# VectorE clears the key tile early, constant rows travel with the gate rows, and GpSimd adds the output stage's shift

## What was changed

- VectorE clears KZ as well as QZ before its first modulation sum, eight memsets more; the weights that lay in KZ now stream into VA and WA. VA's ones are written by GpSimd after block 0's scale and shift, no longer by VectorE.
- The six fixed-row memsets of GpSimd are gone. The small tile SPL, whose transposition gives the F rows, holds nine columns per head, (1, 1, 1, F parts, -1, -1, -1); rows 0 to 5 go to QZ and rows 3 to 8 to KZ. So one ScalarE copy of 72 rows takes the place of two of 24 with different signs, and it and the transposition come one projection earlier.
- The 16 row transfers keep their number, with six rows each. TensorE waits for the four of heads 0 and 1 before the first score, and for the other twelve before head 2. The copied rows lie in BCE, where the reciprocals go, so VectorE waits for all sixteen before its first reciprocal.
- The squares of the norm lie in the part of BIGA that block 3 will fill.
- In the output stage GpSimd adds the shift on all sixteen tiles.

```diff
-                WB = [KZ[:, i * 1024:(i + 1) * 1024] for i in range(16)]
+                WB = [VA[:, i * 1024:(i + 1) * 1024] for i in range(12)] + [WA[i][:] for i in range(4)]
-                    SQ = sbt(phW, "sqA", 4096, BF16)
+                    SQ = AP(BIGA, 16384, 3 * 512, [[2048, 8], [1, 512]])
-                ROWS = PTA[:, 0:2048]
+                ROWS = BCE[:].bitcast(BF16)
-                def pool_fixed_rows():
-                    n = 0
-                    for parity in range(2):
-                        pa = 64 - parity * 64
-                        for t, p0, cnt, v in ((KZF, pa, 64, 0.0), (KZF, pa, 3, BF16_ONE_PAIR), (QZF, pa + 32, 3, BF16_ONE_PAIR)):
...
                     pool.wait_ge(s_modps, 16)
-                    pool.wait_ge(s_zero, 9)
-                    pool_fixed_rows()
+                    pool.wait_ge(s_h, 8)
+                    pool.memset(VAF[:, :, 32:64], BF16_ONE_PAIR).then_inc(s_ones, 1)
...
-                    sp.wait_ge(s_kz, 6)
-                    sp.wait_ge(s_qz, 32)
+                    sp.wait_ge(s_zero, 18)
+                    sp.wait_ge(s_rows, 1)
                     for h in range(8):
                         pa = 64 - (h % 2) * 64
-                        if h == 0:
-                            sp.wait_ge(s_rows, 2)
-                        sp.dma_start(out=QZ[pa:pa + 3, h * 2048:(h + 1) * 2048], in_=ROWS[3 * h:3 * h + 3, :]).then_inc(s_aug, 16)
-                        sp.dma_start(out=KZ[pa + 32:pa + 35, h * 2048:(h + 1) * 2048],
-                                     in_=ROWS[32 + 3 * h:35 + 3 * h, :]).then_inc(s_aug, 16)
+                        sp.dma_start(out=QZ[pa:pa + 6, h * 2048:(h + 1) * 2048],
+                                     in_=ROWS[9 * h:9 * h + 6, :]).then_inc(s_aug[h // 2 > 0], 16)
+                        sp.dma_start(out=KZ[pa:pa + 6, h * 2048:(h + 1) * 2048],
+                                     in_=ROWS[9 * h + 3:9 * h + 9, :]).then_inc(s_aug[h // 2 > 0], 16)
...
-                            if blk == 3 and s == 7:
+                            if blk == 3 and s == 6:
                                 pe_rows()
...
-                    pe.wait_ge(s_aug, 256)
+                    pe.wait_ge(s_aug[0], 64)
...
+                    if g == 40:
+                        pe.wait_ge(s_aug[1], 192)
...
-                        for ch in range(2, 4):
-                            act_q(blk, ch)
+                        act_q(blk, 2)
+                        if blk == 3:
+                            act.wait_ge(s_rowps, 1)
+                            act.wait_ge(s_xn, 32)
+                            act.activation(ROWS[0:72, :], ROWPS[0:72, :], AF.Copy).then_inc(s_rows, 1)
+                        act_q(blk, 3)
...
-                            act.activation(ROWS[0:24, :], ROWPS[0:24, :], AF.Copy, scale=-1.0).then_inc(s_rows, 1)
-                            act.activation(ROWS[32:56, :], ROWPS[0:24, :], AF.Copy).then_inc(s_rows, 1)
...
-                    dve.memset(AP(VA, NVA, 64, [[192, 64], [1, 64]]), 1.0).then_inc(s_zero, 1)
+                    for hq in range(8):
+                        dve.memset(KZF[:, hq * 1024:(hq + 1) * 1024], 0.0).then_inc(s_zero, 1)
+                    spl = SPL[:].rearrange("p (n l) -> p n l", l=9)
+                    dve.memset(spl[:, :, 0:3], 1.0).then_inc(s_zero, 1)
+                    dve.memset(spl[:, :, 6:9], -1.0).then_inc(s_zero, 1)
...
+                        if b == 0:
+                            dve.wait_ge(s_aug[0], 64)
+                            dve.wait_ge(s_aug[1], 192)
                         dve.reciprocal(RD[b % 2][p0:p0 + 64, :], ob[64 - p0:128 - p0, :]).then_inc(s_rd, 1)
...
-                    for t in range(0, 16, 2):
+                    for t in range(16):
                         pool.wait_ge(s_h0, t + 1)
                         if t >= 3:
                             pool.wait_ge(s_tp, t - 2)
                         pool.tensor_tensor(HB[t % 3][:], H0[t % 2][:], BC[2][:], ALU.add).then_inc(s_hbp, 1)
...
-                            if u >= 2 and u % 2 == 0:
-                                dve.wait_ge(s_hbp, u // 2)
+                            if u >= 2:
+                                dve.wait_ge(s_hbp, u - 1)
                             dve.scalar_tensor_tensor(H0[u % 2][:], X1[u % 3][:], SS[:, 48 + u: 49 + u], BC[1][:], ALU.mult,
                                                      ALU.mult).then_inc(s_h0, 1)
-                            if u % 2 == 1:
-                                dve.wait_ge(s_h0, u + 1)
-                                if u >= 3:
-                                    dve.wait_ge(s_tp, u - 2)
-                                dve.tensor_tensor(HB[u % 3][:], H0[u % 2][:], BC[2][:], ALU.add).then_inc(s_hbd, 1)
```

More of the change, by code:

```diff
@@ L174, in build_nc @@
                 R1 = GT[:, 0:128]
-                SPL = sbt(ph, "SPL", 384, BF16)
+                SPL = sbt(ph, "SPL", 16 * 72, BF16)
                 KZ = sbt(ph, "KZ", 8 * 2048, BF16)
@@ L189, in build_nc @@
                 s_zero = sem("dve_qz_zero")
-                s_kz = sem("pool_kz_fixed_rows")
+                s_ones = sem("pool_va_ones")
                 s_rowps = sem("pe_cs_rows")
                 s_rows = sem("act_cs_rows")
-                s_aug = sem("dma_cs_rows")
+                s_aug = [sem(f"dma_cs_rows{i}") for i in range(2)]
                 s_qps = sem("pe_q")
@@ L245, in build_nc @@
                 RD = [BCE[:, i * 512:(i + 1) * 512] for i in range(2)]
-                ROWS = PTA[:, 0:2048]
+                ROWS = BCE[:].bitcast(BF16)
                 PT = [PTA[:, i * 1024:(i + 1) * 1024] for i in range(3)]
                 KZF = KZ[:].bitcast(F32)
-                QZF = QZ[:].bitcast(F32)
-                def heads4(t, p0, n, parity):
-                    return t[p0:p0 + n, :].rearrange("p (c l) -> p c l", l=2048)[:, :, parity * 1024:(parity + 1) * 1024]
-                def pool_fixed_rows():
-                    n = 0
-                    for parity in range(2):
-                        pa = 64 - parity * 64
-                        for t, p0, cnt, v in ((KZF, pa, 64, 0.0), (KZF, pa, 3, BF16_ONE_PAIR), (QZF, pa + 32, 3, BF16_ONE_PAIR)):
[L259 to L262, removed]
+                VAF = VA[:].bitcast(F32).rearrange("p (n l) -> p n l", l=96)
                 def pool_f():
@@ L318, in pe_ssum @@
                     for kc in range(8):
-                        i = pe.matmul(PS[4 + blk % 2], onesD[:, :], SQ[:, kc * 512:(kc + 1) * 512],
+                        i = pe.matmul(PS[4 + blk % 2], onesD[:, :], hblk(kc, 3),
                                       start=(kc == 0), stop=(kc == 7))
@@ L408, in pe_rows @@
                     for tt in range(16):
-                        i = pe.matmul(ROWPS[0:24, tt * 128:(tt + 1) * 128], SPL[:, tt * 24:(tt + 1) * 24], ident_b,
+                        i = pe.matmul(ROWPS[0:72, tt * 128:(tt + 1) * 128], SPL[:, tt * 72:(tt + 1) * 72], ident_b,
                                       is_transpose=True)
@@ L443, in act_square @@
                         act.wait_ge(s_ssum, blk)
-                    act.activation(SQ[:, 0:4096], XB[blk % 2], AF.Square).then_inc(s_sq, 1)
+                    act.activation(SQ, XB[blk % 2].rearrange("p (c l) -> p c l", l=512), AF.Square).then_inc(s_sq, 1)
                 def act_rstd(blk):
@@ L482, in act_f @@
                             act_square(1)
-                        for ch in range(2, 4):
-                            act_q(blk, ch)
+                        act_q(blk, 2)
[4 more added lines that the diff above has]
+                        act_q(blk, 3)
                         if blk == 0:
                             act_rstd(1)
-                        if blk == 3:
-                            act.wait_ge(s_rowps, 1)
-                            act.activation(ROWS[0:24, :], ROWPS[0:24, :], AF.Copy, scale=-1.0).then_inc(s_rows, 1)
-                            act.activation(ROWS[32:56, :], ROWPS[0:24, :], AF.Copy).then_inc(s_rows, 1)
                         for tt in range(blk * 4, blk * 4 + 4):
                             act.wait_ge(s_vps, tt + 1)
+                            if tt == 0:
+                                act.wait_ge(s_ones, 1)
                             act.activation(AP(VA, NVA, tt * 768, [[192, 4], [128, 2], [1, 64]]),
@@ L539, in dve_gates2 @@
                     r1 = R1.rearrange("p (t h) -> p t h", h=8)
-                    hi, mid, lo = [AP(SPL, 384, r, [[24, 16], [3, 8]]) for r in range(3)]
+                    hi, mid, lo = [AP(SPL, 1152, 3 + r, [[72, 16], [9, 8]]) for r in range(3)]
                     dve.wait_ge(s_g, 20)
@@ L1163, in build_nc @@
                 s_hbp = sem("pool_hb")
-                s_hbd = sem("dve_hb")
                 s_tp = sem("pe_htrans")
@@ L1194, in pe_htrans @@
                 def pe_htrans(t):
[L1195 to L1198, removed]
+                    pe.wait_ge(s_hbp, t + 1)
                     if t >= 2:
@@ L1289, in pool_u @@
```

(2 more changed lines are left out.)

## What the kernel has to compute

```python
mod = jax.nn.silu(c) @ w_ada[l] + b_ada[l]
sh1, sc1, gt1, sh2, sc2, gt2 = [m[:, None, :] for m in jnp.split(mod, N_MOD, axis=-1)]
h = rmsnorm(x, g_pre_mix[l]) * (1.0 + sc1) + sh1
z = h @ w_in[l]                      # (2048 x 1024) @ (1024 x IN_COLS) per core
fq, fk, fv, ff, mq, mk, mv, mi, mf, mo = jnp.split(z, cuts, axis=-1)
...
# fox_attention, per head, causal:
F = jnp.cumsum(log_f.astype(jnp.float32), axis=-1)
s = q @ k.T * dh ** -0.5 + F[q, None] - F[None, k]
o = softmax(where(causal, s, -inf)) @ v
...
mix = jnp.concatenate([fox_o, mlstm_o], axis=-1) @ w_out[l]
x = x + gt1 * rmsnorm(mix, g_post_mix[l])
h = rmsnorm(x, g_pre_ffn[l]) * (1.0 + sc2) + sh2      # input of the FFN
```

## Baseline

| what | value |
|---|---|
| median of three runs | 1087.96 us |
| the profiled execution | 1084.06 us, span of its slowest core 1082.5 us |
| TensorE, VectorE, ScalarE, GpSimd busy | 86%, 65%, 49%, 28% |
| share of the chain that ended last | TensorE 71%, VectorE 11%, issue 8%, ScalarE 5%, DMA 3% |
| first wada weights to the last landed | 1.63 to about 36 us |
| VectorE's memsets of QZ, and of VA | from 4.05 us, 0.91 us each; 13.29 us, 3.47 us |
| first VectorE normalisation of block 0 | 33.01 us |
| ScalarE's two copies of the F rows | 151.68 and 153.57 us, 1.87 us each |
| output stage, one pair of tiles | 10.0 us on VectorE |

### Its profile

How to read it: one execution, slowest core, us unless ns; L and a number is a source line. 1 busy time by engine, 2 the same in 40 slices (tenths; PEclk the granted TensorE clock), 3 DMA queues, 4 the chain that set the end, 5 groups by cost and what they waited for, 6 DMA issues and landing times.

```text
span 1082.5 us, 15227 instructions; the slowest of 8 cores (1075.4 to 1082.5 us)
## 1 busy us (share of the span) xinstructions
PE 925.7 (86%) x5140; PEld 441.4 (41%) x5237; DVE 700.0 (65%) x739; ACT 528.0 (49%) x722; POOL 299.8 (28%) x280
## 2 busy tenths in 40 slices
PE   1279986999888967987687599999999999999997
PEld 0134443544333434435343244444444444444443
DVE  4758544788866767768499777777777777232222
ACT  1034445888684555546478554444444444311111
POOL 5520000110002454348022134444444443100000
PEclk9679997999998988989799799999999999999999
DMA  9955005667231600204577134444522220143331
GB/s 184 176 157 127 2 5 81 96 92 127 1 1 30 127 11 2 40 1 79 118 243 223 78 49 78 79 78 79 78 40 39 39 39 12 59 156 117 117 115 61
DMA packets 40170, 87.52 MB, mean 81 GB/s; under 512 B 7792, under 2 KB 8048, under 8 KB 39840
## 3 DMA queue, kind: packets, MB, share of 16 engines
q0 software_dynamic: 21456, 41.59, 24.6%
q1 hardware_dynamic: 18640, 44.95, 14.8%
HBM read 111.12 MB, written 16.79 MB: 118 GB/s over the span
## 4 chain that ended last, share of the span: by engine, by line
PE 71%; DVE 11%; issue 8%; ACT 5%; DMA 3%; SPq 1%; POOL 1%; DVEq 0%; another core or an unknown queue 0%; ACTq 0%; POOLq 0%
PE ps L1317 28%; PE ps L1393 14%; PE ps L420 6%; PE ps L799 6%; PE ps L344 5%; PE ps L435 4%; ACT sb_ptf L497 3%; DMA sb_KZ<-wada 3%; PE ps L811 2%; DVE sb_BIGA L506 2%; DVE sb_x1C L1253 2%; DVE sb_Ym L1093 1%; PE ps L1215 1%; PE ps L352 1%; DVE sb_h0C L1263 1%
## 5 line engine op out<-in xcount | busy, mean ns | idle before, releaser
L1317 PE MATMUL ps<-sb_BIGA,sb_AR 128*128 128x512 bf16 x1380 | 304.0, 380 | 1.5
L1350 DVE SCALAR_TENSOR_TENSOR sb_AR<-ps,sb_smalls,sb_AR 128x1024 f32<-128x1024 f32 (+2 forms) x176 | 225.7, 1283 | 84.8 <-ACT sb_AR L1326 75.7
L1317 PEld LDWEIGHTS ps<-sb_BIGA,sb_AR 128*128 128x128 bf16 x1408 | 138.1, 98 | 166.9 <-issue 1.9
L1326 ACT ACTIVATE sb_AR<-ps,sb_smalls 128x1024 f32<-128x1024 f32 x88 | 106.0, 1204 | 158.5 <-PE ps L1317 158.5
L497 ACT ACTIVATE sb_ptf<-ps 128x1024 bf16<-128x1024 f32 (+2 forms) x160 | 134.3, 894 | 37.8 <-PE ps L424 16.7
L1393 PE MATMUL ps<-sb_wd,sb_G 128*128 128x512 bf16 x690 | 151.4, 379 | 0.7
L609 DVE RECIPROCAL sb_BCE<-ps 64x512 f32<-64x512 f32 x32 | 107.4, 3355 | 50.6 <-PE ps L435 44.7
L1304 POOL TENSOR_TENSOR sb_G<-sb_AR 128x2048 bf16<-128x2048 f32 x22 | 99.7, 4530 | 70.4 <-DVE sb_AR L1350 70.4
L420 PE MATMUL ps<-sb_AR,sb_KZ 128*128 128x512 bf16 (+3 forms) x311 | 89.6, 357 | 26.5 <-DMA sb_KZ<-sb_ptf 12.7
L1393 PEld LDWEIGHTS ps<-sb_wd,sb_G 128*128 128x128 bf16 x704 | 68.9, 98 | 83.1
L1429 DVE SCALAR_TENSOR_TENSOR sb_BIGA<-ps,sb_ssE,sb_BCE 128x1024 f32<-128x1024 f32 x16 | 20.5, 1284 | 109.8 <-ACT sb_ssE L1422 109.8
(11 more groups left out here) (169 smaller groups left out, 1174.1 us busy)
## 6 DMA issues: line engine op xcount, KB each, us to landing
sb_AR<-wup POOLq DMA_DIRECT2D x44, 256.0 KB, 3.7
sb_OT<-xT SPq DMA_DIRECT2D x4, 2048.0 KB, 16.2
sb_wa<-wada POOLq DMA_DIRECT2D x32, 256.0 KB, 3.7
sb_xtC<-x SPq DMA_DIRECT2D x16, 512.0 KB, 4.6
x1s<-sb_x1C SPq DMA_DIRECT2D x16, 512.0 KB, 5.3
sb_BIGA<-x1s SPq DMA_DIRECT2D x16, 512.0 KB, 4.9
out<-sb_BIGA SPq DMA_DIRECT2D x16, 512.0 KB, 2.9
sb_FW<-wfm POOLq DMA_DIRECT2D x24, 256.0 KB, 7.5
```

Source lines behind the costliest of these rows:

```text
L1317: ii = pe.matmul(PS[4 * (w % 2) + blk], W[w % 4][:, kc * 128:(kc + 1) * 128], hblk(kc, blk), start=(kc == 0), stop=(kc == 7))
L1326: act.activation(ACC[w % 3][:, hf * 1024:(hf + 1) * 1024], PSALL[:, o + hf * 1024: o + (hf + 1) * 1024], AF.Identity, bias=smalls[:, C_FCB ...
L1350: dve.scalar_tensor_tensor(ACC[w % 3][:, lo:hi], PSALL[:, o + lo - sh: o + hi - sh], smalls[:, C_FCW + ch * 3 + tap: C_FCW + ch * 3 + tap ...
```

## Expected

TensorE was taken as the limit except at the start, before attention and in the output stage, where VectorE sets the pace; 14 + 11 + 2 = 27 us off 1088.0 gave 1061 us, range 1055 to 1068.

## On the chip

The kernel now needs 1.7% less time.

The changed kernel takes 1070.24 us, the median of four runs (1068.39 to 1071.56), against 1087.95 us for the kernel before. The ratio is 0.9834, with a 95% interval of 0.9813 to 0.9855: faster by 17.7 us or 1.7%, clear of the noise but under 2%, where 27 us or 2.5% were forecast with a range that ended at 1068. The profiled execution took 1069.09 us.

A forecast was written before the change was run, and what follows sets the result against it.

The forecast's parts named there:

- sending the rows some 3 us earlier: Before attention: earlier row transfers, with four sufficing for heads 0 and 1, start scores about 160 instead of 171.09, minus 11 us.
- only 3 of the 17 us at the start lost to the stream: At the start: part of the 17 us is lost as projection weights and second input block stream until about 62.
- term of 14 us: At the start: the eight scale-and-shift operations shrink from 21.91 to about 5 us; after streaming losses, minus 14 us.
- VectorE's longer clearing: At the start: VectorE's extra memsets end near 22 us, before the input is needed at 33, so cost nothing.
- The way to a slower kernel: At the start: longer clearing holds back GpSimd's weight-transfer issues, modulation comes late, near 1092 us; chance of slower 0.02.
- The output stage: Output stage: one VectorE add fewer, one more stretched residual add per pair; 2.9 us less 1.1, so minus 2 us.

## Review

### Why the prediction was wrong in size

**The main cause of the gain: the first score waits for the four row transfers of heads 0 and 1 and no longer for all sixteen.** The prediction gave 11 us to this wait and to sending the rows some 3 us earlier, as scores beginning about 160 instead of 171. TensorE's wait before the first score fell from 12.73 to 0.94 us. From the first v product to the first score took 91.2 us before and 81.5 after, on the mean of the cores: 9.7 us. With TensorE made to wait for all sixteen row transfers again, and nothing else altered, it waited 10.0 us, the first score came at 163.8 instead of 154.3, where it came in a variant of the same session that left this wait alone, and attention behind it was no shorter (162.4 us, against 162.9 in that variant and 162.2 in the changed kernel profiled again). So the gain is kept in full, and it is over half of the 17.7 us that the change brought. With all sixteen awaited, the stretch from the first v product to the first score took 91.1 us, as before the change: sending the rows earlier brought nothing by itself. They were sent 2.3 us earlier after the first v product, not 3; but from the first v product to the last took 80.1 us instead of 78.8, 0.8 of it in the first block's v products, which follow a long wait at a lowered clock (7.88 us against 7.07), and issuing the sixteen took 12.1 us instead of 11.4. This part missed by 1.3 us.

**The step that failed: only 3 of the 17 us at the start lost to the stream.** The prediction said that the scale-and-shift operations, freed from GpSimd's memsets, would give 17 us, and that only 3 of them would be lost to weights and input that were still streaming. This term of 14 us measured 4.4: it alone is 9.6 us short, and the whole gain fell 9.3 us short. The first half held: eight operations took 3.74 us instead of 21.91. The second did not: the first v product came 4.4 us earlier, not 14 (78.0 to 73.6). The next thing that the path needs is the second input block, and it landed at 65.1 us before and at 66.4 after. Before, two slacks lay behind that landing, hidden by the slow operations: the squares began 5.7 us later, at 70.8, and lay finished for 1.8 us, until TensorE took up their sum at 76.2. With the block landing when it did, those 7.5 us are all that an earlier TensorE could win. Of them went 1.3 because the block came later and 1.6 because the sum of the squares, at a lowered clock after the wait, took 3.55 us instead of 1.89. That leaves 4.6 against the 4.4 measured. A wait of 13.06 us for the squares took the place of the old waits. The prediction had the stream end at about 62 us and put a guess of 3 us on it, instead of asking which transfer the following step waits for, and what lies behind its landing: 3.6 us of squares, then 3.6 us of their sum.

That the stream sets this is shown, not only read. With the v weights sent only after the second block had landed, that block came at 58.0 us, and the v products then waited 5.7 us for their weights. With the v weights left out altogether, the block landed at 59.1 instead of 65.5 and the first v product came at 66.3 instead of 72.7, and the kernel took 1059.26 us against 1063.74. With the third block held until the second had landed, nothing moved: landing 65.5, first v product 72.7, as in the changed kernel profiled again. So it was not the third block's earlier transfer that ate the gain. What made the second block land 1.3 us later in the first profile (0.4 in the second) is not shown.

Of queues the Trainium skill, "DMA: Bandwidth & Descriptors", section "Queues, rings and completion order", says that each transfer engine takes turns between its queues, a packet at a time. The trace agrees that they move together: from 42 to 62 us GpSimd's queue moved 2.54 MB of weights and SyncE's 1.20 MB of input, 187 GB/s in all, and from 60 to 70 us, with the weights in, the rate was 313 GB/s.

**VectorE's longer clearing cost next to nothing, as forecast.** Its memsets ended at 22 us, the modulation sums caught up by 24, and block 0's first normalisation began at 33.28 against 33.01. The way to a slower kernel, weights held back by the clearing, did not come: GpSimd's issues took 8.73 us where they had taken 8.65.

**The output stage gave what was forecast.** 2 us were predicted from one VectorE add less and one more stretched add per pair of tiles; a pair went from 10.0 to 9.66 us, 2.7 over eight pairs, and the stage from 91.4 to 89.4 us, and to 89.0 in the second profile. No run took this part back by itself, so its share is read from the profiles. An add of VectorE with both inputs in SBUF takes 1.23 us alone and 2.27 where GpSimd's add overlaps it, ending 1.08 us after GpSimd's. The Trainium skill, "SBUF — State Buffer", section "SBUF: two separate sides", calls the pair of ports that the two engines share an exclusive lock, held for a whole instruction. The traces agree, at the start too: the scale-and-shift operation took 3.7 us beside GpSimd's memsets of 3.6 and 0.5 without.

**What the sum adds up to.** 4.4 us at the start, 9.7 to the first score and 2.0 in the output stage are 16.1 us. Attention took 2.7 us more than before in the first profile of the changed kernel, and 1.7 less in the second. So the first pair of profiles differs by 13.7 us on the mean of the cores and by 15.0 on the slowest, less than the 17.7 between the medians (the profiled execution of the kernel before, 1084.06 us, was its shortest); in the second session the changed kernel was 20.5 us faster, 1063.74 against 1084.28. The swing in attention isn't the change's doing as far as the runs show: two profiles of the same kernel differ by 4.4 us there. Of these, 3.5 are one wait of ScalarE without a named releaser, 7.4 us in the first profile and 3.9 in the second, which goes when four small transfers are taken out of the stage, as told below. In the kernel before that wait is 2.6 us; whether the change lengthens it stays open.

### What to carry to other kernels

When a wait on the path is to be removed, look for what the step behind it needs and when that arrives: here an input block had landed 5.7 us before its squares began, and the squares lay finished for 1.8 us before they were summed, and this slack, not the 18 us of the removed wait, bounded the gain. A wait for many transfers of which the first consumer needs a few is worth about the time in which the rest are issued: here the last twelve took 9.1 us, some 0.7 each, and the wait cost 10.0. Where work is moved off another engine's critical operations, the gain must be read at the next transfer, not at the operation.

### What the runs showed of the hardware

- Four transfers of 4 KB, each made of elements of 4 bytes, kept the transfer engines about half busy for some 30 us at 1 GB/s. While they ran, ScalarE waited for something that the trace doesn't name, 4.0 to 9.3 us by core in the first profile of the changed kernel and 2.7 to 7.4 in the second, and from 270 to 300 us TensorE's granted clock was 0.83. Why the transfers hold ScalarE up is not shown. Without them in the stage, attention took 156.8 us instead of 162.2 to 166.6. They can't simply be sent later: behind attention they stood ahead of the next weights and cost 19.6 us. Sending them earlier, or in another layout, wasn't tried.
- Around the 13 us wait TensorE's granted clock was 0.62 of full speed from 60 to 70 us and 0.70 from 70 to 80, so part of both stretches at the lower of its two levels, 1.2 GHz and not 2.4, and the eight products of the sum took 3.57 us where they take 1.89 at full speed. After waits of 4.70 and 6.53 us, in the runs with the v weights held back and left out, they took 3.35 and 3.57. Here a gap on the path cost its length and 1.5 to 1.7 us more for the sum alone.
- A transfer of 2 MB of input took 23 to 24 us beside the weights, and 9 to 11 us after they were in (the second and third blocks of the kernel before).
